# Retention phase: the sixth half swap moved behind the first value piece, and the scores of two heads alternated tile by tile

### Which function is being tuned?

```python
def rotary(x, pos):
    ...
    x1, x2 = xf[..., :half], xf[..., half:]
    return jnp.concatenate([x1 * cos - x2 * sin, x2 * cos + x1 * sin], axis=-1)

def retention(q, k, v, s0, chunk):
    ...
    def step(s, blk):
        qb, kb, vb = blk
        a = jnp.einsum('bihd,bjhd->bhij', qb, kb) * d_intra
        o = (jnp.einsum('bhij,bjhe->bihe', a, vb)
             + jnp.einsum('bihd,bhde->bihe', qb * d_q[None, :, :, None], s))
        s = s * d_c[:, None, None] + jnp.einsum('bjhd,bjhe->bhde', kb * d_k[None, :, :, None], vb)
        return s, o
```

### What was edited?

The first five swaps are issued as before. The sixth is issued after the first piece of the value projection (two tiles of tokens). The scores were computed head by head, each in three groups of tiles (4, 4 and 1); now the outer loop goes over the groups of tiles, two banks are taken at once, and within a group the heads alternate for each tile. The projection turns behind a group of tiles are 8 where they were 4 behind each head's group, so their number is the same. VectorE takes the scores in the new order.

```diff
                 def _(pe):
-                    for x in range(2):
-                        for s, (a, w) in enumerate(STREAMS):
-                            ring.acquire(pe, 3 * x + s)
-                            pe.matmul(ps[:, ring.bank(3 * x + s), 0:w], swap,
-                                      raw_qk[:, x, RAW[s][0]:RAW[s][0] + w],
-                                      start=True, stop=True).then_inc(bank_ready, 1)
+                    def swap_halves(n):
+
+                        x, s = divmod(n, 3)
+                        u, w = RAW[s]
+                        ring.acquire(pe, n)
+                        pe.matmul(ps[:, ring.bank(n), 0:w], swap, raw_qk[:, x, u:u + w],
+                                  start=True, stop=True).then_inc(bank_ready, 1)
+
+                    for n in range(5):
+                        swap_halves(n)
                     await_split(pe, L, first + 1)
                     for e, (t, c) in enumerate(VN):
...
                         mm.then_inc(proj_done, 1)
+                        if e == 0:
+                            swap_halves(5)
...
-                    for h in range(2):
-                        for n, (t, c) in enumerate(G3):
-                            e = 10 + 3 * h + n
-                            ring.acquire(pe, e)
-                            for j in range(c):
-                                mm = pe.matmul(ps[:, ring.bank(e), P * j:P * j + P],
+                    for n, (t, c) in enumerate(G3):
+                        e = 10 + 2 * n
+                        ring.acquire(pe, e)
+                        ring.acquire(pe, e + 1)
+                        for j in range(c):
+                            for h in range(2):
+                                mm = pe.matmul(ps[:, ring.bank(e + h), P * j:P * j + P],
                                                Q4(k_)[64 * h:64 * h + 64, t + j, :],
                                                Q4(q)[64 * h:64 * h + 64, t + j, :], start=True, stop=True)
-                            mm.then_inc(bank_ready, 1)
-                            turns(fill, 4)
+                                if j == c - 1:
+                                    mm.then_inc(bank_ready, 1)
+                        turns(fill, 8)
...
-                    for h in range(2):
-                        for n, (t, c) in enumerate(G3):
-                            e = 10 + 3 * h + n
+                    for n, (t, c) in enumerate(G3):
+                        for h in range(2):
+                            e = 10 + 2 * n + h
                             dve.wait_ge(bank_ready, e + 1)
```

### What does the profiler show before the change?

The page is one execution under the profiler, slowest core; times in us unless marked ns, Lnnn a source line. Parts: engine busy times, 40 slices in busy tenths (PEclk is TensorE's granted clock), DMA queues, the critical chain, the costliest instruction groups (busy, mean ns, idle before and its releaser), DMA issues. The chain is left out here.

```text
span 3206.2 us, 55431 instructions
## 1 busy us (share of the span) xinstructions
PE 3006.2 (94%) x23900; PEld 2694.3 (84%) x23900; DVE 1095.6 (34%) x2533; ACT 1017.2 (32%) x1826; POOL 799.8 (25%) x520
## 2 busy tenths in 40 slices
PE   5899999999999999999989999999999999999996
PEld 2887888888888898999857888888888898899995
DVE  1412133343524433155143212333344424422631
ACT  2211333223434544222041214233225534531201
POOL 0121222212323322432112112122213323323320
PEclk9899999999999999999989999999999999999998
DMA  7212122212112111253442202112212212123324
GB/s 269 74 36 93 57 75 81 91 39 89 57 52 56 58 46 55 97 179 97 145 151 86 92 30 97 52 71 82 95 35 64 59 52 56 59 85 137 130 97 166
DMA packets 109890, 275.92 MB, mean 86 GB/s; under 512 B 38288, under 2 KB 44560, under 8 KB 108496
## 3 DMA queue, kind: packets, MB, share of 16 engines
q1 hardware_dynamic: 109648, 272.39, 25.0%
HBM read 214.75 MB, written 62.05 MB: 86 GB/s over the span
## 5 line engine op out<-in xcount | busy, mean ns | idle before, releaser
L248 PE MATMUL ps<-sb_h_split,sb_w_split 128*128 128x364 f32 (+1 forms) x3312 | 1180.1, 356 | 57.5 <-PEq L221 29.8
L249 PE MATMUL ps<-sb_h_split,sb_w_split 128*128 128x364 f32 (+1 forms) x3312 | 1091.4, 330 | 0.0
L250 PE MATMUL ps<-sb_h_split,sb_w_split 128*128 128x364 f32 (+1 forms) x3312 | 1091.0, 329 | 0.0
L248 PEld LDWEIGHTS ps<-sb_h_split,sb_w_split 128*128 128x128 f32 x3312 | 627.5, 189 | 125.7 <-issue 79.9
L302 POOL CAST sb_w_split<-sb_w_raw 128x1024 fp32r<-128x1024 f32 x154 | 166.7, 1082 | 2001.4 <-PE ps L250 1659.8
L249 PEld LDWEIGHTS ps<-sb_h_split,sb_w_split 128*128 128x128 f32 x3312 | 628.6, 190 | 6.4
L250 PEld LDWEIGHTS ps<-sb_h_split,sb_w_split 128*128 128x128 f32 x3312 | 626.1, 189 | 0.1
L304 POOL TENSOR_TENSOR sb_w_split<-sb_w_raw,sb_w_split 128x1024 fp32r<-128x1024 f32 x154 | 370.2, 2404 | 12.3
L1195 DVE COPY sb_fox<-ps 128x512 f32<-128x512 f32 (+3 forms) x208 | 109.0, 541 | 330.9 <-PE ps L1086 330.4
L290 ACT ACTIVATE sb_raw_qk<-ps 128x364 f32<-128x364 f32 (+2 forms) x176 | 64.5, 393 | 328.2 <-PE ps L250 328.2
L1136 ACT ACTIVATE sb_fox<-sb_fox 128x128 f32<-128x128 f32 (+5 forms) x144 | 111.2, 773 | 94.0 <-DVE sb_fox L1173 93.8
(11 more groups left out here) (263 smaller groups left out, 4381.5 us busy)
## 6 DMA issues: line engine op xcount, KB each, us to landing
sb_w_raw<-in_wblk SPq DMA_DIRECT2D x154, 512.0 KB, 4.7
sb_raw_qk<-scratch_gate SPq DMA_DIRECT2D x24, 544.0 KB, 3.6
sb_fox<-scratch_fcum SPq DMA_DIRECT2D x8, 1600.0 KB, 7.1
sb_w_raw<-in_wbr SPq DMA_DIRECT2D x48, 256.0 KB, 4.1
sb_w_raw<-in_adaw SPq DMA_DIRECT2D x20, 512.0 KB, 15.9
sb_norm_layer<-scratch_x SPq DMA_DIRECT2D x8, 1088.0 KB, 9.1
scratch_gate<-sb_fox SPq DMA_DIRECT2D x16, 544.0 KB
scratch_gate<-sb_delta SPq DMA_DIRECT2D x16, 544.0 KB
```

The lines of the kernel that those rows point to most:

```text
L248: pe.matmul(out, w_hi, x_hi, start=first, stop=False)
L249: pe.matmul(out, w_hi, x_lo, start=False, stop=False)
L250: return pe.matmul(out, w_lo, x_hi, start=False, stop=last)
```

### How fast was the old version?

| | |
|---|---|
| median of three runs | 3208.89 us (3205.9 to 3210.63) |
| profiled execution | 3208.62 us, span 3206.2 us |
| TensorE busy | 3006.2 us (94%) |
| weight loads busy | 2694.3 us (84%) |
| VectorE busy | 1095.6 us (34%) |
| ScalarE busy | 1017.2 us (32%) |
| GpSimd busy | 799.8 us (25%) |
| mean granted TensorE clock | 0.985 |

### What was predicted before the run?

TensorE, busy for 94% of the span, was taken to bound the kernel. Wait 14.4, scores 9, shape changes 1 and clock 1 summed to 25, so 3208.9 would fall to 3183.5 us, range 3177 to 3192.

### What happened to the run time?

The kernel now needs 1.0% less time.

The kernel after takes 3174.3 us (median of six runs, 3172.49 to 3177.01). The kernel before, run beside it again, takes 3207.39 us (six runs, 3205.25 to 3217.37). The ratio is 0.9896, with a 95% interval of 0.9886 to 0.9907: 33.1 us less, where 25 were forecast.

What follows compares the result with a forecast made beforehand.

Steps and rivals of the forecast that it cites:

- the wait goes entirely: At the four retention groups' starts, TensorE's wait ahead of the sixth half swap should go entirely, 14.4 us.
- the clock returns "perhaps 1 us": Granted TensorE clock, 0.78 from 136.2 to 144 us behind the first group's gap; perhaps 1 us returns without the gap.
- alternating row halves overlap like column halves: Retention's scores, alternating array rows 0 to 63 and 64 to 127, overlap as state updates do; 9 us taken.
- lower bound of 8 us: Scores' gain if they overlap like the attention scores, which alternate rows: ratio 0.64 to the swaps' pace, giving 8 us.
- both of its own bounds: Two estimates of the scores' gain: 11.9 us at the state updates' pace, 8 us by the attention scores' ratio.
- fewer changes of shape save 1 us: In each retention group, three changes of shape less on TensorE; 1 us in all.
- no new wait appears: VectorE's products now come in pairs, 1.4 us under some 4 us of projection, so no wait grows.
- the swap itself costs the same: Half swaps on TensorE: the forecast's sum has no term for a change in their own busy time.
- The strongest way to slower: Interleaving two banks and reloading weights breaks the stream; score passes at 0.3 us cost 21 us more: 3215 us; slower 0.01.

### Why was the prediction wrong in size?

The cause of the measured outcome: of the 33.6 us that the four retention groups lost, 14.4 us are TensorE's wait ahead of the sixth half swap, 12.4 us come with the scores, about 5.7 us are a lower TensorE clock that followed the wait and vanished with it, and 1.1 us went at the edges of the wait, the swap's own saving among them. The time of 3174.3 us lay 9.2 us under the forecast of 3183.5 and under the range. Of this, 7.7 us are saving beyond the forecast (33.1 against 25.4), and 1.5 us come from the kernel before, which took 3207.39 us beside the kernel after and not 3208.9. The retention groups, where the whole saving lies, show 33.6 us.

- **That the wait goes entirely (14.4 us): right.** The first value piece's split was ready, and no wait of TensorE stands in front of the sixth swap any more. TensorE's idle time in the four groups fell from 24.3 to 10.0 us. With the swap alone moved, the groups took 21.2 us less.
- **That the clock returns "perhaps 1 us": this is the step that failed most.** The forecast had read the clock of one stretch of one group (0.78 over 7.8 us, which was worth 1.5 us by itself), booked 1 us and didn't look at the other three starts. Before, the four starts had 3.5, 3.5, 0 and 6.7 us at 1.2 GHz; after, none. Three useless matmuls put into the gap left the sixth swap nearly as late as before (0.6 us sooner over four starts), brought the clock to 1.00 in every start and made the groups 6.4 us and the kernel 5.6 us faster (3203.77 against 3209.33 us). Without the 0.6 us that is 5.7 us. Moving the swap alone gives the same price: 21.2 us less the wait of 14.4 and about 1.0 at its edges leave 5.8. The idle time therefore had a second price, four tenths of its length.
  The Trainium skill, TensorE: Matmul & The Clock Gate, section Why this matters for your kernels, advises against idle gaps between bursts of matmuls since the clock falls to half after them. Three of the four starts of this trace agree; in the third, with a gap of 3.28 us like that of the first, the clock stayed at 1.00.
- **That alternating row halves overlap like column halves: the overlap is right, and its 9 us are near.** The scores' busy time fell by 11.1 us (22.4 to 11.3), close to the pace of the state updates, which alternate column halves (10.5 us). A clump is what TensorE issues of the scores without a projection turn in between. With three clumps, but the large ones on the same rows with alternating banks, the scores were busy 18.4 us, so the row halves give 7.1 us in the large clumps. Another 1.9 us come from the small clump (the last tile of each head, 0.49 us where there were two clumps of 0.48), in which joining and alternation went together. Of the 7.1 us only 4.3 need the alternation tile by tile, as two heads issued one after the other in one clump take 15.6 us. The forecast's lower bound of 8 us was worked out wrong: 165,900 columns at 3.90 us for 4,224 take 153 us and not 139, the ratio is 0.58 and not 0.64, and the gain by it is 9.4 us. The 9 us lay below both of its own bounds.
  The Trainium skill, TensorEngine Tiling (Array Packing), section Gotcha 1: PSUM Pressure, has different row tiles write to different banks, and the kernel does; the run with different banks and the same rows shows that banks alone bring no overlap.
- **That fewer changes of shape save 1 us: mis-sized.** Three clumps of scores where there were six saved 1.3 us beside the scores' row (the scores alone made the groups 12.4 us shorter) and at least 2.1 us within it: 16 score instructions on the same rows take 2.05 us in one clump and 2.32 us in two. Together that is 3.4 us, and up to 5.3 with the small clump. That the 1.3 us look like the forecast's 1 is luck: the rest of the joining is hidden in the scores' own 11.1 us.
- **That no new wait appears: right.** The wait ahead of the modulation's transposes is 3.4 us before and after, and no other wait of retention grew. The prediction's words that TensorE stands still only at the barrier and at the sixth swap leave this wait out, which changed nothing in the sum.
- **That the swap itself costs the same: not priced, 0.7 us.** All swaps went from 17.6 to 16.9 us. About 0.3 us of this is the clock again: at the fourth start the sixth swap took 0.69 us, elsewhere 0.43. The rest, with some 0.7 us more at the edges of the wait, makes the 1.1 us above; how it divides stays open.
- **The strongest way to slower** (every score pass at 0.3 us) didn't occur: 144 passes took 11.3 us, 0.08 us each.

The sum as measured is wait 14.4, edges 1.1, clock 5.7, scores' row 11.1 and beside it 1.3, or 33.6 us, where the forecast had 14.4 + 0 + 1 + 9 + 1 = 25.4.

### What carries over to other kernels?

Price a gap of TensorE, where it bounds the kernel, twice: by its length in the waits, and by the granted clock of the stretch behind it, read at every place where the gap occurs and not at one. In this kernel short float32 matmuls of 64 rows were cheapest in one clump (issued without other matmuls in between) that alternates the two row halves tile by tile: 16 instructions took 1.16 us so, and 2.32 us as two clumps on one row half each. When parts of a change are told apart by a few microseconds, compare the same stretch of the traces: work that is the same in all of them, outside the four retention groups, took between 2670.0 and 2677.1 us here.

### What did the runs show of the hardware that was not expected?

- **A wait of 3.3 to 4.3 us ahead of the sixth swap and the value projection was followed by 3.5 us at 1.2 GHz in two groups (waits of 3.28 and 3.56), 6.7 us in one (4.28) and none in one (3.28).** It was the same three of four places with the scores changed alone (mean clocks over 16 us of 0.89, 0.89, 1.00 and 0.79). What decides between them stays open.
- **The lower clock cost less than half of its stretch.** The 13.7 us at 1.2 GHz cost 5.7 us, 1.5 us for each stretch of 3.5.
- **Two heads issued one after the other overlap by themselves.** A clump of 16 score instructions took 2.05 us on the same rows with alternating banks, 1.71 us with eight on one row half and then eight on the other, and 1.16 us alternating. The last is what 8 instructions on one row half took in the kernel before.
- **Weight loads ran over matmuls on the same rows too:** in the clump of 16 on the same rows the loads were busy 1.85 us of the 2.05. The ends of matmuls are modelled in the profile, so how far a load and a matmul overlap is less certain than the two busy times.
